# Mixer rounds of a hybrid layer with tanh gates, two gate buffers and scores issued first

**Profile.** One profiled execution on the slowest core, in us unless ns is written; L12 is line 12 of the kernel. 1 busy time (PEld: TensorE's weight loads), 2 busy tenths in 40 slices (PEclk: granted clock), 3 DMA queues, 4 the chain that ended last, 5 costly groups with the idle time before them and its releaser, 6 DMA issues.

```text
span 1073.9 us, 15383 instructions
## 1 busy us (share of the span) xinstructions
PE 997.1 (93%) x4634; PEld 754.4 (70%) x4635; DVE 830.7 (77%) x1374; ACT 690.6 (64%) x1012; POOL 150.8 (14%) x159
## 2 busy tenths in 40 slices
PE   5999777699979999999999999999999999988796
PEld 4887456687537777777777777777777777766475
DVE  6636867564679888888888888888888888776896
ACT  5324975512127777778777777777777877766546
POOL 1000000000011212212212212212211212211000
PEclk9999998699999999999999999999999999999999
DMA  6422010323218999999999899999999899997871
GB/s 198 162 79 79 20 60 0 142 114 137 99 49 313 341 373 371 359 375 361 372 377 371 342 363 351 359 364 360 347 338 370 347 370 382 366 380 310 343 305 78
DMA packets 69522, 290.61 MB, mean 271 GB/s; under 512 B 22384, under 2 KB 22896, under 8 KB 43376
## 3 DMA queue, kind: packets, MB, share of 16 engines
q1 hardware_dynamic: 50192, 255.54, 61.9%
q0 software_dynamic: 19008, 33.60, 8.3%
q10 hardware_dynamic: 288, 1.05, 0.3%
HBM read 286.97 MB, written 38.80 MB: 303 GB/s over the span
## 4 chain that ended last, share of the span: by engine, by line
PE 51%; DMA 21%; DVE 17%; ACT 6%; issue 4%; SPq 1%; DVEq 0%; ACTq 0%; POOLq 0%
DMA WD<-in_w_dram 14%; PE PS L2042 6%; PE PS L2044 6%; PE PS L2043 6%; PE PS L2065 6%; DVE ul L1408 4%; PE PS L1794 4%; PE PS L1796 4%; PE PS L1795 4%; DMA RU<-in_w_dram 3%; PE PS L2029 3%; ACT uh L897 2%; DMA TL<-routed 2%; PE PS L2069 2%; PE PS L2071 2%
## 5 line engine op out<-in xcount | busy, mean ns | idle before, releaser
L1408 DVE TENSOR_TENSOR ul<-RU,uh 128x2048 fp32r<-128x2048 f32 x132 | 302.0, 2289 | 71.7 <-ACT uh L897 71.7
L897 ACT ACTIVATE uh<-RU 128x2048 fp32r<-128x2048 f32 x132 | 253.5, 1922 | 8.3 <-issue 8.0
L2042 PE MATMUL PS<-ul,xgh 128*128 128x512 f32 x528 | 212.5, 402 | 0.0
L2044 PE MATMUL PS<-uh,xgl 128*128 128x512 f32 x528 | 206.7, 391 | 0.0
L2043 PE MATMUL PS<-uh,xgh 128*128 128x512 f32 x528 | 205.4, 389 | 0.0
L946 ACT ACTIVATE WK<-PS,wgt 128x512 f32<-128x512 f32 x132 | 90.8, 688 | 115.8 <-PE PS L2071 115.8
L1722 POOL DMA_INDIRECT routed<-WK,ixd x66 | 68.2, 1033 | 510.6 <-DVE raw L1379 254.7
L2065 PE MATMUL PS<-WD,WK 128*128 128x512 f32 x264 | 134.8, 592 | 3.1 <-ACT WK L937 1.8
L2044 PEld LDWEIGHTS PS<-uh,xgl 128*128 128x128 f32 x528 | 99.1, 188 | 22.1
L2043 PEld LDWEIGHTS PS<-uh,xgh 128*128 128x128 f32 x528 | 99.5, 188 | 19.0
L2042 PEld LDWEIGHTS PS<-ul,xgh 128*128 128x128 f32 x528 | 99.9, 189 | 18.2
(11 more groups left out here) (285 smaller groups left out, 1630.6 us busy)
## 6 DMA issues: line engine op xcount, KB each, us to landing
RU<-in_w_dram SPq DMA_DIRECT2D x132, 1024.0 KB, 8.7
WD<-in_w_dram SPq DMA_DIRECT2D x66, 1024.0 KB, 12.9
TL<-routed SPq DMA_DIRECT2D x16, 1024.0 KB, 13.3
wraw<-in_w_in_dram SPq DMA_DIRECT2D x20, 512.0 KB, 5.4
wraw<-in_w_out_dram SPq DMA_DIRECT2D x8, 512.0 KB, 3.5
TL<-in_w_ple_gate_dram SPq DMA_DIRECT2D x2, 2048.0 KB, 11.4
h<-in_x_dram SPq DMA_DIRECT2D x4, 512.0 KB, 7.4
swu<-in_ws_dram SPq DMA_DIRECT2D x2, 1024.0 KB, 5.8
```

What stands on the lines that cost most here:

```text
L897: act.activation(up_half(uh[w][:, :], g), up_half(RU[:, w, :], g), ACT.Copy).then_inc(up_hi, 1)
L1408: v.tensor_tensor(up_half(ul[w][:, :], g), up_half(RU[:, w, :], g), up_half(uh[w][:, :], g), ALU.subtract).then_inc(up_lo, 1)
L2042: pe.matmul(up_bank(s % 2), xh, up_cols(ul[w][:, :], c), start=(c == 0), stop=False)
L2044: mm = pe.matmul(up_bank(s % 2), xl, up_cols(uh[w][:, :], c), start=False, stop=(c == KC - 1))
```

**Old kernel.**

| what | value |
|---|---|
| median of 3 executions | 1082.5 us (1080.45 to 1087.39) |
| the profiled execution's own time | 1075.39 us |
| its span in the trace | 1073.9 us |
| its mean granted TensorE clock | 0.982 |
| PE, DVE, ACT busy over the span | 93%, 77%, 64% |

**Task.**

```python
z = rms_norm(h) @ W_in                    # columns = [rec_x | rec_gate | q | k | v], 512 each
xc = causal_depthwise_conv4(rec_x) + conv_b
r = sigmoid(blockdiag(xc, w_a) + b_a)
i = sigmoid(blockdiag(xc, w_i) + b_i)
log_a = -8.0 * r * softplus(-rg_lambda)
a, mult = exp(log_a), sqrt(-expm1(2 * log_a))
hrec = linear_recurrence(a, mult * i * xc)          # h[t] = a[t] * h[t-1] + u[t]
y_rec = rms_norm(hrec * gelu(rec_gate), g_rec)
w = softmax(q1 @ k1.T / 8) - lam * softmax(q2 @ k2.T / 8)   # causal, 4 heads, 128-query blocks
y_att = rms_norm(w @ v, g_sub) * 0.8
h = h + concat(y_rec, y_att) @ W_out
```

**Change tried.** The two recurrence gates are computed as tanh of half the argument instead of sigmoid; the halves go into the constants (biases, `SP8`, the square root's scale) and into an addition of one, on VectorE within an existing instruction and on GpSimd as an instruction of its own. The gate and its work buffer alternate between `gs`, `gq` and two buffers of the convolution that are free by then, and the tanh of a gate and the product after it stand one place further down the next round's list. Quarter 0 of block 4 (rec_gate) gets a buffer of its own and is split in round 2; quarter 0 of block 5 is split in round 6. On TensorE the two steps of scores of a round stand ahead of its projection unit instead of behind it.

```diff
...
         with ExitStack() as after_attention:
-            WS = after_attention.enter_context(nc.sbuf_tensor("WS", [P, 10240], F32R))
+            WS = after_attention.enter_context(nc.sbuf_tensor("WS", [P, 16384], F32R))
         with ExitStack() as rounded_in_loop:
...
         gt = pre(T)
+        gate_in = [gs, xr[:, 0:T]]
+        gate_work = [gq, xc[:, 0, :]]
         qk = pre(2, BANK)
...
         last_lo = [WS[:, a + 2 * BANK:a + 4 * BANK] for a in (0, H * T, 8192)] + [wl[:, 3, :]]
+        own_hi, own_lo = WS[:, 14336:15360], WS[:, 15360:16384]
         ysq = MX[:, 2564:2564 + RC * T].rearrange("p (c t) -> p c t", c=RC)
...
         rec_y = sem("rec_y")
+        rec_i = sem("rec_i")
         rec_x = sem("rec_x")
...
-            if j == 0:
+            if j == 0 or (j, q) == (4, 0):
                 return
-            if j == 6 and q < 3:
+            if (j, q) == (5, 0):
+                eng.wait_ge(w_read, 3 * 3 + 1)
+            elif j == 6 and q < 3:
                 eng.wait_ge(att_pv, NS)
...
         def split_parts(j, q):
+            if j == 4 and q == 0:
+                return own_hi, own_lo
             return (last_hi[q], last_lo[q]) if j == 6 else (wh[:, q, :], wl[:, q, :])
...
                 else:
-                    if k > RC:
-                        eng.wait_ge(rec_y, k - RC)
-                    act.activation(gs, PS[:, n % 2, :], ACT.Copy).then_inc(z_free, 1)
+                    if k == RC + 1:
+                        eng.wait_ge(rec_conv, RC)
+                        eng.wait_ge(rec_x, RC - 1)
+                    elif k > RC + 1:
+                        eng.wait_ge(rec_y, k - RC - 1)
+                    act.activation(gate_in[k % 2], PS[:, n % 2, :], ACT.Copy).then_inc(z_free, 1)
                     eng.wait_ge(z_free, n + 1)
-                    act.activation(gq, gs, ACT.Square).then_inc(gate_sq, 1)
+                    act.activation(gate_work[k % 2], gate_in[k % 2], ACT.Square).then_inc(gate_sq, 1)
+
+            def gate_tanh(c):
+                eng.wait_ge(gate_t, c + 1)
+                act.activation(gate_work[c % 2], gt, ACT.Tanh, scale=GELU_B).then_inc(gate_th, 1)
...
                         eng.wait_ge(rec_h, c)
-                    act.activation(dst, PS[:, n % 2, :], ACT.Sigmoid, bias=cols[:, bias, c:c + 1]).then_inc(z_free, 1)
+                    act.activation(dst, PS[:, n % 2, :], ACT.Tanh, scale=0.5, bias=cols[:, bias, c:c + 1]).then_inc(z_free, 1)
...
                     act.activation(rec_rstd[:, :], rec_rstd[:, :], ACT.Sqrt).then_inc(mixn_a, 1)
-                if RC < k <= 2 * RC:
-                    eng.wait_ge(gate_t, k - RC)
-                    act.activation(gq, gt, ACT.Tanh, scale=GELU_B).then_inc(gate_th, 1)
                 if k < 2 * RC:
                     evac_z(k)
-                if k == RC - 1:
-                    split_hi(4, 0)
-                if k == 2 * RC:
-
-                    for c in range(RC):
-                        eng.wait_ge(rec_y, c + 1)
-                        eng.wait_ge(z_full, len(ring))
-                        act.activation(ah[:, c, :], yT[:, c, :], ACT.Copy, scale=cols[:, GR, c:c + 1]).then_inc(yh_done, 1)
                 if k >= 2:
...
                     split_hi(4, 1)
+                if RC < k < 2 * RC:
+                    gate_tanh(k - 1 - RC)
+                if k == 2 * RC:
+
+                    for c in range(RC):
+                        eng.wait_ge(rec_y, c + 1)
+                        eng.wait_ge(z_full, len(ring))
+                        act.activation(ah[:, c, :], yT[:, c, :], ACT.Copy, scale=cols[:, GR, c:c + 1]).then_inc(yh_done, 1)
                 if 1 <= k <= RC:
...
                     eng.wait_ge(rec_q, k)
-                    act.activation(th, th, ACT.Sqrt).then_inc(rec_m, 1)
+                    act.activation(th, th, ACT.Sqrt, scale=0.25).then_inc(rec_m, 1)
+                if k == RC - 2:
+                    split_hi(4, 0)
+                if k == 2 * RC - 2:
+                    split_hi(5, 0)
                 if k == 2 * RC - 1:
-                    for q in range(4):
-                        split_hi(5, q)
+                    split_hi(5, 1)
+                    gate_tanh(RC - 1)
+                    split_hi(5, 2)
+                    split_hi(5, 3)
...
                                            lam[:, j:j + 1]).then_inc(lam_v, 1)
+                ch.link(v.tensor_scalar(cols[:, BA:BI + 1, :], cols[:, BA:BI + 1, :], 0.5, None, ALU.mult))
                 L = cols[:, RL, :]
...
                                                op0=ALU.mult, op1=ALU.add))
-                ch.link(v.tensor_scalar(cols[:, SP8, :], cols[:, SP8, :], RG_C, None, ALU.mult))
+                ch.link(v.tensor_scalar(cols[:, SP8, :], cols[:, SP8, :], RG_C / 2, None, ALU.mult))
                 ch.link(v.tensor_scalar(gsub[:, :], gsub[:, :], 1.0 - LAM_INIT, None, ALU.mult))
...
                 eng.wait_ge(gate_th, c + 1)
-                ch.link(v.scalar_tensor_tensor(out=gq, in0=gq, scalar=1.0, in1=gs, op0=ALU.add, op1=ALU.mult))
+                g = gate_work[c % 2]
+                ch.link(v.scalar_tensor_tensor(out=g, in0=g, scalar=1.0, in1=gate_in[c % 2], op0=ALU.add, op1=ALU.mult))
                 eng.wait_ge(rec_h, RC)
-                v.scalar_tensor_tensor(out=yT[:, c, :], in0=gq, scalar=0.5, in1=yT[:, c, :],
+                v.scalar_tensor_tensor(out=yT[:, c, :], in0=g, scalar=0.5, in1=yT[:, c, :],
                                        op0=ALU.mult, op1=ALU.mult).then_inc(rec_y, 1)
...
             for k in range(NSLOT):
-                if RC < k <= 2 * RC:
-                    gated(k - 1 - RC)
                 if k < RC:
...
                 if k == RC - 1:
-                    split_lo(4, (0,))
+                    split_lo(4, (1,))
                 if k < 8:
...
                     smax(2 * k + 1)
+                if RC < k < 2 * RC:
+                    gated(k - 1 - RC)
                 if 1 <= k <= RC:
...
                     eng.wait_ge(z_free, ring_at[("I", c)] + 1)
-                    v.tensor_scalar(rg, rg, cols[:, SP8, c:c + 1], None, ALU.mult).then_inc(rec_la, 1)
+                    v.tensor_scalar(rg, rg, ones[:, 0:1], cols[:, SP8, c:c + 1], ALU.add, ALU.mult).then_inc(rec_la, 1)
                 if k == RC - 1:
-                    split_lo(4, (1,))
+                    split_lo(4, (2,))
                 if k < 8:
...
                     combine(2 * k + 1)
-                if k == RC - 1:
-                    split_lo(4, (2,))
                 if k == 2 * RC:
...
                     eng.wait_ge(gate_sq, c + 1)
-                    ch.link(v.tensor_scalar(gt, gq, GELU_A, 1.0, ALU.mult, ALU.add))
-                    v.tensor_tensor(gt, gt, gs, ALU.mult).then_inc(gate_t, 1)
+                    ch.link(v.tensor_scalar(gt, gate_work[c % 2], GELU_A, 1.0, ALU.mult, ALU.add))
+                    v.tensor_tensor(gt, gt, gate_in[c % 2], ALU.mult).then_inc(gate_t, 1)
+                if k == RC - 2:
+                    split_lo(4, (0,))
+                if k == 2 * RC - 2:
+                    split_lo(5, (0,))
                 if k == 2 * RC - 1:
-                    split_lo(5)
+                    split_lo(5, (1,))
+                    gated(RC - 1)
+                    split_lo(5, (2, 3))
...
                 eng.wait_ge(z_free, ring_at[("I", c)] + 1)
+                g.tensor_scalar(ig, ig, 1.0, None, ALU.add).then_inc(rec_i, 1)
+                eng.wait_ge(rec_i, c + 1)
                 g.tensor_tensor(ig, ig, xc[:, c % 2, :], ALU.mult).then_inc(rec_x, 1)
...
                 eng.wait_ge(z_free, n - 1)
-                split_products(n % 2, 3 + k // RC, [[(tuple(w[:, q, (c % 2) * BANK + c0:(c % 2) * BANK + c0 + P] for w in (wh, wl)),
+                split_products(n % 2, 3 + k // RC, [[(tuple(w[:, (c % 2) * BANK + c0:(c % 2) * BANK + c0 + P] for w in split_parts(3 + k // RC, q)),
                                                       tuple(a[:, c, :] for a in (ah, al)))
...
             for k in range(NSLOT):
+                if k < 8:
+                    scores_(2 * k)
+                    scores_(2 * k + 1)
                 if k < 2 * RC:
...
                     unit(ring_at[("I", k - 1)], [(wib[:, k - 1, :], xc[:, (k - 1) % 2, :])])
-                if k < 8:
-                    scores_(2 * k)
-                    scores_(2 * k + 1)
                 if k >= 1:
```

More of the change, by code:

```diff
@@ L816, in _ @@
                     act.activation(rec_rstd[:, :], rec_rstd[:, :], ACT.Sqrt).then_inc(mixn_a, 1)
-                if RC < k <= 2 * RC:
-                    eng.wait_ge(gate_t, k - RC)
-                    act.activation(gq, gt, ACT.Tanh, scale=GELU_B).then_inc(gate_th, 1)
                 if k < 2 * RC:
                     evac_z(k)
+                if k >= 2:
+                    evac_o(2 * k - 4)
+                    evac_o(2 * k - 3)
                 if k == RC - 1:
-                    split_hi(4, 0)
+                    split_hi(4, 1)
+                if RC < k < 2 * RC:
```

(6 more changed lines are left out.)

**Estimate beforehand.** The prediction took the mixer rounds to be bound by engines waiting for each other, not by any single engine. Its terms, 2 + 5 + 4 - 3, gave 8 us gained: 1074.5 us, with a range of 1064 to 1084.

**After the run.** The edit cost 1.4% of the run time.

The changed kernel takes 1099.33 us (median of 4, 1095.65 to 1103.64) against 1082.68 us before (4 executions, 1080.45 to 1087.39). The ratio is 1.0145, with a 95% interval of 1.0106 to 1.0184: about 16.7 us slower. The profiled execution took 1100.2 us, its span is 1098.7 us.

What follows compares the result with a forecast made beforehand.

Steps and rivals of the forecast that it cites:

- No single engine bounds the rounds; waits in fixed lists do: Mixer rounds, about 94 to 209 us: engines, each working in order, wait for each other; TensorE busy 12.3 of 20 us.
- Tanh gates for 2 us: Rounds 1 to 4: one of three 1.28 us table loads drops per round; only round 4 and one other counted, 2 us.
- the second gate buffer for 4 us: Two 1.5 us waits for the gated product go, and tanh and product leave the chain of rounds 5 to 7: 4 us.
- The earlier split of a quarter brings nothing: Splitting a quarter earlier only moves VectorE work within its chain, so it was counted as no gain.
- Scores ahead of the unit gain 5 us in the later rounds: Scores ahead of the projection remove VectorE's two waits for them, 9.9 us; half was counted, 5 us.
- The loop of the first rounds costs 1 us each, 3 us in all: Rounds 1 to 3: projection waits behind scores and exponentials, 7.3 us against 7.0; about 1 us longer each, 3 us back.
- The way to the other side: Rounds 1 to 3: TensorE idles, its clock drops, units take 9.8 us instead of 4.9; 15 us more, about 1090 us.
- What the rounds lose moves the end one for one: Stages behind the mixer start only when it is done, so the rounds' gain was taken to move the end equally.

**Why the prediction was wrong.**

The prediction was 1074.5 us, 8 us faster than before; measured were 1099.3 us, 16.7 us slower. The main cause is that TensorE issues a round's scores ahead of its projection unit. Scores have to wait for the exponentials that free their banks, and with them now waits everything behind. Done alone in the kernel before, this reordering made it 1.0159 of before (1.0113 to 1.0205); with the scores put back alone in the changed kernel, it took 0.9946 (0.9919 to 0.9974), which is 22.9 us less than the changed kernel's time by the medians.

- **No single engine bounds the rounds; waits in fixed lists do.** Right. In the changed kernel VectorE was busy 30.9 us and ScalarE 22.7 us of 94 to 147 us, where they had been busy 43.4 and 39.3, and TensorE no more than before.
- **Tanh gates for 2 us and the second gate buffer for 4 us.** The sum of 6 us fits, the shares are not shown. With the scores put back, the other parts together gained 5.8 us by the ratio (interval 2.8 to 8.7) and 4.3 by the medians. ScalarE has 9 table loads of 1.28 us in the mixer where it had 14. What each part brought was not measured, but the gain lies in rounds 4 to 7: from the evacuation of the first gate unit to the sums of squares it takes 49.5 us instead of 55.6, while the first four rounds are no shorter. The Trainium skill, "ScalarE: Activation LUTs", section "Table sets: the hidden batching unit", says that exp and tanh share a set and that activations should be batched by set. The trace agrees, as no load stands between the tanh gates and the exponentials, and each load that is left takes 1283 ns.
- **The earlier split of a quarter brings nothing.** Not measured by itself. With the scores put back, the distance from the third to the fourth convolution grew from 12.4 to 13.8 us, as VectorE's part of a quarter's split, about 1.2 us, is now done there, and the time from the first evacuation to that of the first gate unit changed by less than half a microsecond.
- **Scores ahead of the unit gain 5 us in the later rounds.** This step failed. It counted a wait that goes away, VectorE's 9.9 us for scores, and not the one that comes. With scores ahead in rounds 4 to 7 only, the kernel took 1082.2 us against 1076.5 with all behind, 5.8 us more. In the traces the stretch from the first gate unit's evacuation to the sums of squares shows what is lost: 55.6 us before, 56.0 with the scores moved alone, 49.5 with the other parts alone, 56.6 with both. So the scores ahead gained nothing by themselves there, and they took away the gain of the tanh gates and buffers; the terms of the sum do not add. In the trace ScalarE's evacuation of the unit stands ahead of the gate's tanh and the next exponentials in its list, and the unit now stands behind the scores, which wait for the exponentials: in 160 to 210 us of the changed kernel ScalarE waited 22.7 us for units. That ScalarE's order alone makes this loss is not shown. Moving the exponentials ahead of the evacuation took these waits away but the kernel was at 1.0044 of before, as other waits came. With the tanh moved too it was at 0.9972 (0.9946 to 0.9998), which overlaps with the 0.9946 of scores behind but does not beat it.
- **The loop of the first rounds costs 1 us each, 3 us in all.** This is the step that decided the outcome. The loop itself was named rightly: exponentials, scores, unit, evacuation, convolution, row maxima. Its size was wrong: putting the scores back in the first four rounds alone took the changed kernel from 1099.3 to 1082.2 us, so it costs 17.1 us there. By the sum's own figures, 7.3 us against 7.0, it would have been 0.3 us a round. It missed three things, whose figures overlap. First, it compared only rounds 1 and 2. From round 0 to round 1 TensorE had run a whole unit ahead, and there the convolutions were 7.7 us apart and now are 15.8: 8.1 us lost at one place. Second, the sum took a unit at 4.9 us, from a count of 97 products in 20 us; at full clock a unit took about 5.6 us. In the changed kernel the units of rounds 1 to 3 took 7.9, 8.2 and 7.8 us, since their first products ran at the 1.2 GHz level after TensorE had sat idle, for 6.0 us ahead of round 1's scores. Over the three rounds that is about 7 us more than at full clock. Third, in round 0 too the scores now stand ahead of the unit, and the first convolution starts 1.8 us later. Until the evacuation of the first gate unit the loss is 17.5 us.
- **The way to the other side.** It named the lower clock in this loop, with 15 us and about 1090 us. The mechanism is shown and the price was overstated, as a unit returned to full clock midway. With 54 products more to keep TensorE busy while the scores waited, the granted clock of 94 to 147 us rose from 0.77 to 0.94, and the time fell from 1099.3 to 1093.1 us; by the ratios to before it is 3 us. So of the 17.1 us of the first four rounds about 6 are the clock, at most about 7 by the units' lengths, and the rest is what the loop costs by its order: with those products the convolutions were still 15.0, 13.8 and 14.7 us apart. It gave slower by over 1% a chance of 0.10, and that is what came.
- **What the rounds lose moves the end one for one.** It held: the sums of squares start 18.5 us later in the trace, and the medians are 16.7 us apart, with an interval of 11 to 20 us.

The Trainium skill, "TensorE: Matmul & The Clock Gate", section "Loop structure matters more than you think", says that the loop nest decides whether products run at the full clock, and shows as the bad case a long wait for DMA ahead of each product, which then runs at the lower one. The trace agrees on the order of the loop, with a wait for exponentials in the place of DMA: of two kernels that differ in nothing but the place of the scores, the one with them behind had a granted clock of 0.89 in 94 to 147 us and the one with them ahead 0.77; moved alone in the kernel before, they brought it from 0.95 to 0.83.

**What to carry to other kernels.**

When an instruction group is moved ahead in one engine's list, list first what it waits for: that wait is handed on to everything it was moved ahead of. Follow the list of every engine around once, from the wait to itself, and count the loop for each pair of rounds, the first included, where an engine may have run ahead. Work whose inputs are ready (here the projection unit) can stand in front of the wait, where it fills the time; here the granted clock of the first rounds was 0.89 with the unit in front and 0.77 with it behind. And do not add up gains that were each estimated alone: here the 6 us that the other parts brought in the later rounds were gone once the scores stood ahead.

**What the runs showed of the hardware.**

Extra products made the kernel faster: 24, 18 and 12 of 512 columns, where TensorE would have waited, brought 6.2 us by the medians. The start of the first unit after them is in the trace of that kernel (PE, start us, us):

```profile
94.61 5.60 PE L1900 MATMUL PS<-ah,wh 128*128 128x512 f32 x24
100.78 0.49 PE L1874 MATMUL PS<-WK 64*128 64x128 f32 x4 [0.57 <-ACT WK L806]
102.05 0.49 PE L1874 MATMUL PS<-WK 64*128 64x128 f32 x4 [0.77 <-ACT WK L806]
102.47 0.55 PE L1820 MATMUL PS<-al,wh 128*128 128x512 f32 x1
102.82 0.63 PE L1821 MATMUL PS<-ah,wh 128*128 128x512 f32 x1
...
105.80 0.58 PE L1822 MATMUL PS<-ah,wl 128*128 128x512 f32 x1
106.22 0.39 PE L1820 MATMUL PS<-al,wh 128*128 128x512 f32 x1
```

I had not expected the clock to fall here: the added products ran on to 100.2 us, and the two gaps left are 0.57 and 0.77 us with small score products between them, and still the unit ran at the lower level from 102.8 to 106.2 us. What brought the clock down there stays open.
